# First-layer modulation tiles moved out of the mixer into the modulation stage and two norms

## What was changed

The modulation stage makes 28 tiles, in loads of 1, 1, 2, 4, 8 and 12 tiles, and turns no rows. The first norm makes 12 tiles behind its sums of squares, the second norm eight, one behind each chunk's transposes; both load theirs in three pieces and add the bias at the end of VectorE's list. In the first norm the mixer's first weights are asked for ahead of the tiles, and its four tables behind them, with a semaphore of their own. The mixer makes no tiles; each of its heads turns 13 units, the extra one between the backward and the forward pass. Layer 1 keeps its 48 tiles in the expert stage.

```diff
--- before.py
+++ after.py
 PAIRS = HEADS * TOPK
+MOD_TILES = (28, 12, 8, 48)
...
-TURN_MOD, TURN_GLA, TURN_ATT, TURN_OUT = 4, 12, 4, (16, 12)
+TURN_GLA, TURN_ATT, TURN_OUT = 12, 4, (16, 12)
...
+MIXER_AHEAD = 18600
...
         stages = [make(modulation)]
+        first = [sum(MOD_TILES[:n]) for n in range(4)]
         for layer, segs in ((0, (CTX, LAT)), (1, (LAT,))):
             project = make(project_out, a["gla_w_out"] if layer == 0 else a["diff_w_out"], segs[0][0], layer, segs)
             mixer = make(gla if layer == 0 else attention, project["ahead"])
             keys = make(product_keys, layer, segs)
-            stages += [make(norm, layer, B.gains[:, layer], 0, 1, (CTX, LAT), 0, mixer["ahead"]),
+            stages += [make(norm, layer, B.gains[:, layer], 0, 1, (CTX, LAT), 0, mixer["ahead"],
+                            (first[1], MOD_TILES[1]) if layer == 0 else None),
                        mixer, project,
-                       make(norm, layer, B.gains[:, 2 + layer], 3, 4, segs, SPARSE_TILES[layer], keys["ahead"]),
+                       make(norm, layer, B.gains[:, 2 + layer], 3, 4, segs, SPARSE_TILES[layer], keys["ahead"],
+                            (first[2], MOD_TILES[2]) if layer == 0 else None),
                        keys, make(peer, layer, segs)]
...
+class ModBatch:
+    def __init__(self, B, ar, first, count):
+        self.B, self.count = B, count
+        self.at = slice(first, first + count)
+        self.w = ar.take(count * C * P).rearrange("p (m c n) -> p m c n", m=count, c=C)
+        self.out = B.ps[:, 7, 0:2 * count].rearrange("p (m s) -> p m s", s=2)
+        self.ends = (2, 6, count)
+        self.landed, self.summed = [B.sem(f"tile_in{n}") for n in range(len(self.ends))], B.sem("summed")
+    def load(self, sp):
+        for n, end in enumerate(self.ends):
+            some = slice(self.ends[n - 1] if n else 0, end)
+            sp.dma_start(self.w[:, some].rearrange("p m c n -> p m (c n)"),
+                         self.B.a["w_mod"][self.at][some].rearrange("m p c n -> p m (c n)")).then_inc(self.landed[n], 16)
+    def multiply(self, pe, m):
+        if m == 0 or m in self.ends:
+            pe.wait_ge(self.landed[self.ends.index(m) + 1 if m else 0], 16)
+        for c in range(C):
+            mm = pe.matmul(self.out[:, m, :], self.w[:, m, c, :], self.B.cond[:, c, :], start=c == 0, stop=c == C - 1)
+        if m == self.count - 1:
+            mm.then_inc(self.summed, 1)
+    def add(self, dve):
+        dve.wait_ge(self.summed, 1)
+        dve.tensor_tensor(self.B.mod.rearrange("p l k c s -> p (l k c) s")[:, self.at, :], self.out,
+                          self.B.mod_bias[:, self.at].unsqueeze(2).to_broadcast([P, self.count, 2]), ALU.add)
...
 def modulation(B):
-    SIZES = (1, 1, 2, 4, 4, 4)
+    SIZES, N = (1, 1, 2, 4, 8, 12), MOD_TILES[0]
     FIRST = [sum(SIZES[:n]) for n in range(len(SIZES))]
     ar = Arena(B.mixer_arena)
     raw = ar.take(C * 2).rearrange("p (c s) -> p c s", s=2)
-    w = ar.take(2 * C * C * P).rearrange("p (m c n) -> p m c n", m=2 * C, c=C)
-    out = B.ps[:, 0, 0:4 * C].rearrange("p (m s) -> p m s", s=2)
+    w = ar.take(N * C * P).rearrange("p (m c n) -> p m c n", m=N, c=C)
+    out = B.ps[:, 0, 0:2 * N].rearrange("p (m s) -> p m s", s=2)
-    turner = RowTurner(B, 0, 0, TURN_MOD, [ar.take(2 * D) for _ in range(2)], [ar.take(D) for _ in range(4)])
 
     def sync(sp):
         sp.dma_start(raw, B.a["cond"]).then_inc(cond_in, 16)
@@ -402,15 +438,11 @@
                          ).then_inc(w_in[n], 16)
         for to, at in B.start_loads:
             sp.dma_start(to, at).then_inc(start_in, 16)
-        turner.begin(sp)
-        for n in range(turner.count):
-            turner.follow(sp, n)
-        turner.land(sp)
         sp.wait_ge(start_in, 16 * len(B.start_loads))
 
     def tensor(pe):
         pe.wait_ge(cond_ready, 1)
-        for m in range(2 * C):
+        for m in range(N):
             if m in FIRST:
                 pe.wait_ge(w_in[FIRST.index(m)], 16)
             for c in range(C):
@@ -422,19 +454,17 @@
         act.activation(B.cond, raw, ACT.Silu).then_inc(cond_ready, 1)
 
     def vector(dve):
-        for n in range(turner.count):
-            turner.turn(dve, n)
         dve.wait_ge(cond_in, 32)
         dve.wait_ge(summed, 1)
-        dve.tensor_tensor(B.mod.rearrange("p l k c s -> p (l k c) s")[:, 0:2 * C, :], out,
-                          B.mod_bias[:, 0:2 * C].unsqueeze(2).to_broadcast([P, 2 * C, 2]), ALU.add)
+        dve.tensor_tensor(B.mod.rearrange("p l k c s -> p (l k c) s")[:, 0:N, :], out,
+                          B.mod_bias[:, 0:N].unsqueeze(2).to_broadcast([P, N, 2]), ALU.add)
 
     return {"sync": sync, "tensor": tensor, "scalar": scalar, "vector": vector}
 
 
 
 
-def norm(B, layer, gain, shift, scale, segs, split=0, ahead=None):
+def norm(B, layer, gain, shift, scale, segs, split=0, ahead=(), tiles=None):
 
     dst = B.x
...
@@ -444,6 +474,9 @@
     sq = [ar.take(T) for _ in range(2)]
     ms, r, tmp = ar.take(T), ar.take(T), ar.take(T)
     factor = ar.take(C * 2).rearrange("p (c s) -> p c s", s=2)
+    if not split:
+        ar.at = MIXER_AHEAD
+    mod = ModBatch(B, ar, *tiles) if tiles else None
     used, squared, root, chain_s, scaled, shifted, high, low, row_mm, row_ev = (
         B.sem(x) for x in ("used", "squared", "root", "chain", "scaled", "shifted", "high", "low", "row_mm", "row_ev"))
     rows_at = t0 + n - split * P
@@ -473,6 +506,9 @@
                 mm = pe.matmul(B.ps[:, which, 0:m], B.ones[:, :], sq[c % 2][:, s0:s0 + m],
                                start=c == 0, stop=c == C - 1)
             mm.then_inc(used, 1)
+        if mod and not split:
+            for m in range(mod.count):
+                mod.multiply(pe, m)
         if split:
             for c in range(C):
                 pe.wait_ge(shifted, c + 1)
@@ -482,6 +518,8 @@
                     mm = pe.transpose(B.ps[:, 2 + c % 3, tile * P:tile * P + P],
                                       dst[:, c, rows_at + tile * P:rows_at + tile * P + P], B.ident[:, :])
                 mm.then_inc(row_mm, 1)
+                if mod:
+                    mod.multiply(pe, c)
 
     def vector(dve):
         chain = Chain(chain_s)
@@ -511,6 +549,8 @@
                 dve.wait_ge(row_mm, c + 1)
                 ins = dve.tensor_copy(dst[:, c, rows_at:t0 + n], B.ps[:, 2 + c % 3, 0:split * P])
                 ins.then_inc(row_ev, 1)
+        if mod:
+            mod.add(dve)
 
@@ -522,8 +562,12 @@
 
     def sync(sp):
-        if ahead:
-            ahead(sp)
+        for load in ahead[:1]:
+            load(sp)
+        if mod:
+            mod.load(sp)
+        for load in ahead[1:]:
+            load(sp)
 
     return {"sync": sync, "scalar": scalar, "tensor": tensor, "vector": vector}
...
     ps = B.ps
-    MOD = 4 * C // H
-    BESIDE = [range(MOD * s // CHUNKS, MOD * (s + 1) // CHUNKS) for s in range(CHUNKS)]
-    mod = ModTiles(B, (ar, ar), "mod", 2 * C, 1, ps[:, 7, 0:2 * MOD])
-
-    names = ("const_in", "w_in", "wv_in", "lo_mm", "lo_ev", "u_mm", "u_ev", "z_chain", "z_act", "la_ok", "passed",
+
...
     rows_in = B.h.rearrange("p c t -> p (c t)")
-    BEFORE = TURN_GLA
-    turner = RowTurner(B, 0, TURN_MOD, BEFORE + 2 * CHUNKS * H, [rows_in[:, s * 2 * D:s * 2 * D + 2 * D] for s in range(2)],
+    BEFORE, UNITS_OF_HEAD = TURN_GLA, 2 * CHUNKS + 1
+    turner = RowTurner(B, 0, 0, BEFORE + UNITS_OF_HEAD * H, [rows_in[:, s * 2 * D:s * 2 * D + 2 * D] for s in range(2)],
                        [rows_in[:, 4 * D + s * D:5 * D + s * D] for s in range(2)])
     hidden_in = B.sem("hidden_in")
 
@@ -628,15 +669,15 @@
         sp.dma_start(walpha[0:LOW], B.a["gla_w_alpha"]).then_inc(const_in, 16)
         weights(sp, 0)
         v_weights(sp, 0)
-        sp.dma_start(sums[0], B.a["range_sums"][0]).then_inc(const_in, 16)
-        sp.dma_start(sums[1], B.a["range_sums"][1]).then_inc(const_in, 16)
-        sp.dma_start(masks, B.a["gla_masks"]).then_inc(const_in, 16)
-        sp.dma_start(ngain, B.a["gla_norm_g"]).then_inc(const_in, 16)
+
+    def tables_ahead(sp):
+        sp.dma_start(sums[0], B.a["range_sums"][0]).then_inc(tables_in, 16)
+        sp.dma_start(sums[1], B.a["range_sums"][1]).then_inc(tables_in, 16)
+        sp.dma_start(masks, B.a["gla_masks"]).then_inc(tables_in, 16)
+        sp.dma_start(ngain, B.a["gla_norm_g"]).then_inc(tables_in, 16)
 
     def sync(sp):
         turner.begin(sp)
-        for m in range(2):
-            mod.load(sp, m, m)
         for n in range(6):
             turner.follow(sp, n)
         sp.wait_ge(u_mm, LAST_QKG + 1)
@@ -648,14 +689,11 @@
         for n in range(9, BEFORE):
             turner.follow(sp, n)
         for h in range(H):
-            at = BEFORE + 2 * CHUNKS * h
-            for s in range(CHUNKS):
-                for m in BESIDE[s]:
-                    if MOD * h + m + 2 < MOD * H:
-                        mod.load(sp, MOD * h + m + 2, m % 2)
+            at = BEFORE + UNITS_OF_HEAD * h
```

(39 more changed lines are left out.)

## The program it belongs to

```python
for i in range(2):
    # six vectors of 1024 for the latent tokens and six for the context tokens
    mod_l = split_cols(silu(c) @ w_mod[i] + b_mod[i], (1024,) * 6)
    mod_c = split_cols(silu(c_ctx) @ w_mod[i] + b_mod[i], (1024,) * 6)
    a = rmsnorm(h, norm1_g[i]) * (1 + mod[1]) + mod[0]
    o = gla_mixer(a) if i == 0 else diff_mixer(a)    # gated linear attention, 4 heads
    h = h + mod[2] * o
    f = rmsnorm(h, norm2_g[i]) * (1 + mod[4]) + mod[3]
    h = h + mod[5] * peer_ffn(f)    # 16384 experts, rows of peer_u and peer_v
```

## Where the time went without the edit

| | |
|---|---|
| time, median of 3 runs | 5116.07 us (5114.26 to 5117.12) |
| profiled execution, its own time | 5112.4 us |
| span of the profile | 5110.6 us |
| TensorE matmul busy | 4353.6 us (85%) |
| VectorE busy | 3399.7 us (67%) |
| ScalarE busy | 1214.6 us (24%) |
| stretch 5.50 to 20.00 us: PE busy, granted clock, DMA | 14.43 us, 1.00, 411 GB/s |
| stretch 20.00 to 40.00 us | 20.00 us, 1.00, 336 GB/s |
| stretch 64.50 to 100.00 us (first norm) | 13.41 us, 0.74, 157 GB/s |
| stretch 362.00 to 417.00 us (a backward pass) | 52.70 us, 0.87, 241 GB/s |

### Its profile

One profiled execution on the slowest core, in us unless ns is written; L12 is line 12 of the kernel. 1 busy time (PEld: TensorE's weight loads), 2 busy tenths in 40 slices (PEclk: granted clock), 3 DMA queues, 4 the chain that ended last, 5 costly groups with the idle time before them and its releaser, 6 DMA issues. The chain is left out here.

```text
span 5110.6 us, 54755 instructions
## 1 busy us (share of the span) xinstructions
PE 4353.6 (85%) x18847; PEld 2969.2 (58%) x18847; DVE 3399.7 (67%) x7418; ACT 1214.6 (24%) x2191; POOL 1823.0 (36%) x1652
## 2 busy tenths in 40 slices
PE   7899986693888799999999977886747778999997
PEld 5577664382555566667666644552533435666765
DVE  2366665578878777776777745664687775666665
ACT  2222311110444311111111122331213332222221
POOL 0022111022766555554555500000237774344331
PEclk9899978797999999999999989997878989999998
DMA  6967775612999999999999927667338999999995
GB/s 231 312 184 218 206 212 160 211 45 80 367 376 364 356 372 352 360 360 342 369 354 361 358 92 226 173 187 222 119 102 330 351 341 351 356 356 359 357 357 192
DMA packets 514328, 1407.98 MB, mean 276 GB/s; under 512 B 45693, under 2 KB 128637, under 8 KB 509215
## 3 DMA queue, kind: packets, MB, share of 16 engines
q1 hardware_dynamic: 329758, 733.60, 44.1%
q0 software_dynamic: 184320, 671.17, 34.6%
HBM read 1226.33 MB, written 178.26 MB: 275 GB/s over the span
## 5 line engine op out<-in xcount | busy, mean ns | idle before, releaser
L1723 POOL DMA_INDIRECT expert_rows<-u_rows,peer_arena x640 | 885.1, 1383 | 1274.5 <-DVE expert_rows L2025 1035.9
L1768 PE MATMUL ps<-part_arena,peer_part_arena 128*128 128x384 f32 (+1 forms) x4096 | 1035.4, 335 | 29.8 <-DVE peer_part_arena L2068 27.9
L2025 DVE SCALAR_TENSOR_TENSOR expert_rows<-expert_rows,mixer_in 128x1024 f32<-128x1024 f32 x640 | 761.7, 1223 | 139.2 <-DMA expert_rows<-u_rows,peer_arena 127.2
L1730 POOL DMA_INDIRECT expert_rows<-in_peer_v,peer_arena x640 | 730.6, 1142 | 196.0 <-issue 182.8
L1740 PE MATMUL ps<-expert_rows,peer_arena 128*128 128x512 f32 x1024 | 530.4, 669 | 294.8 <-DVE peer_arena L2033 284.4
L1768 PEld LDWEIGHTS ps<-part_arena,peer_part_arena 128*128 128x128 f32 x4096 | 699.0, 190 | 92.7 <-issue 77.9
L1777 PE MATMUL ps<-best,peer_arena 128*128 128x512 f32 x1540 | 685.3, 592 | 0.0
L1768 PE MATMUL ps<-mixer_in_parts,peer_part_arena 128*128 128x384 f32 (+1 forms) x2048 | 633.2, 309 | 0.0
L1740 PEld LDWEIGHTS ps<-expert_rows,peer_arena 128*128 128x128 f32 x1024 | 209.1, 214 | 560.8 <-issue 307.8
L2052 DVE SCALAR_TENSOR_TENSOR peer_arena<-expert_rows,peer_arena 128x1024 f32<-128x1024 f32 x381 | 489.7, 1285 | 30.2 <-DVE peer_arena L2052 1.9
L1777 PEld LDWEIGHTS ps<-best,peer_arena 128*128 128x128 f32 x1540 | 285.0, 189 | 296.0 <-issue 296.0
(11 more groups left out here) (270 smaller groups left out, 6199.8 us busy)
## 6 DMA issues: line engine op xcount, KB each, us to landing
peer_arena<-in_peer_u SPq DMA_DIRECT2D x256, 512.0 KB
best<-in_peer_v SPq DMA_DIRECT2D x154, 512.0 KB
mixer_arena<-in_peer_u SPq DMA_DIRECT2D x272, 256.0 KB, 7.8
u_rows<-mixer_arena SPq DMA_DIRECT2D x136, 512.0 KB, 6.6
hidden<-in_peer_u SPq DMA_DIRECT2D x240, 256.0 KB, 6.3
u_rows<-hidden SPq DMA_DIRECT2D x120, 512.0 KB, 5.1
gates<-peer_arena SPq DMA_DIRECT2D x20, 2048.0 KB
peer_arena<-in_peer_v SPq DMA_DIRECT2D x52, 512.0 KB
```

What stands on the lines that cost most here:

```text
L1723: pool.indirect_dma_start(u_ring[:, k % U_SLOTS, :], None, u_table, bass.IndirectOffsetOnAxis(u_index[s][:, m:m + 1], 0)).then_inc(u_row_i ...
L1730: pool.indirect_dma_start(v_ring[:, k % V_SLOTS, :], None, v_table, bass.IndirectOffsetOnAxis(v_index[s][:, m:m + 1], 0)).then_inc(v_row_i ...
L1768: mm = pe.matmul(ps[:, 6, 0:dense_tok], left[j % len(left)][:, c, :], right[:, c, :], start=at == 0, stop=at == len(todo) - 1)
L2025: dve.scalar_tensor_tensor(out=rows, in0=rows, scalar=1.0, in1=B.x[:, :, rows_at + s * P:rows_at + s * P + P], op0=ALU.mult, op1=ALU.mult, ...
```

## Measured

New time over old: 1.0061, so slower.

The changed kernel takes 5146.52 us, the median of four runs (5143.60 to 5151.85), against 5115.80 us for the kernel before: ratio 1.0061, 95% interval 1.0041 to 1.0082, 30.7 us slower. The profiled execution took 5151.85 us, the longest of the four, with a span of 5150.1 us.

A forecast was written before the change was run, and what follows sets the result against it. The prediction took TensorE to set the length of the modulation stage ahead of the mixer. Costs of +37, +18 and +12 us, together +67 us, less 42 us gained in the mixer, gave +25 us: 5141 us, range 5104 to 5166.

The forecast's parts named there:

- Modulation stage, forecast +37 us: Modulation stage: twelve more tiles at 3.42 us carry it to about 101 us, four turning units go; net +37 us.
- The pace of the tiles: Stages ahead of the mixer: moved tiles expected mostly at the slow 3.42 us each, not the mixer's 1.84 us.
- The strongest way to the other side: Tiles outside the mixer at 1.84 us, transfers bound modulation stage near 60 us: about 5070 us; chance of faster 0.2.
- First norm, forecast +18 us: First norm: twelve tiles behind the sums take 41 us slow, 22 us fast; mostly slow expected, loads arriving ahead: +18 us.
- Second norm, forecast +12 us: Second norm: eight tiles stand between the transposes, an estimated +12 us.
- Mixer, forecast -42 us: Mixer: loses 32 tiles, 77.7 us busy and 10.8 us of waiting; not all comes back, 42 us saved.
- The gain from the tiles: Mixer's backward passes without tiles: 10 to 13 us saved in each of three heads, 6 in the last.
- The extra unit of turned rows in each head: Mixer, each head: the extra turning unit should hide behind the level sums; no cost counted.

## Looking back

### Why the prediction was right, and which steps missed

The prediction was 5141 us, slower; measured were 5146.52 us. The main cause: the change moved 32 modulation tiles (eight products of a 128x128 weight block with a two-column operand each) out of the mixer into stages where TensorE has little or nothing to hide them behind. They run there mostly at the slower of two paces, and they made the three stages 71 us longer, while the mixer became 39 us shorter. With seven of the eight products of each moved tile left out and every transfer kept, the same three stages were 69.7 us shorter than in the changed kernel, and the kernel took 5076.03 us, 38.6 us less than the kernel before beside it. The costs came nearly as forecast. That the mixer's gain did too is luck: two of its steps missed, in opposite directions.

- **Modulation stage, forecast +37 us.** Measured +37.2 us. Twelve tiles at 3.42 us, less the tail of turned rows (background work on VectorE with its reads and stores) that used to end the stage. That TensorE and not the transfers sets its length was forecast and holds: TensorE was busy for 95.50 of 95.50 us and the transfers for 45% of that time.
- **The pace of the tiles.** The forecast took 3.42 us a tile from the stage before and not the mixer's 1.84 us. That held: 3.42 us there, 3.43 us in most of the first norm, 3.41 us in the second. The granted clock was 0.50 in those parts of the norms at 0.213 us an instruction, and the modulation stage had the same 0.213 us. With four products of 128x512 added to each tile of that stage, the narrow ones fell to 0.09 us an instruction. The slow pace is TensorE's clock at its lower level (1.2 GHz of 1.2 and 2.4). The Trainium skill, page "TensorE: Matmul & The Clock Gate", section "Part 1: The HAM clock gate", says that "the default state is throttled, and activity releases the throttle"; the trace with the four added products agrees, with 2.05 us for a wide product at the stage's start and 1.10 us from 10 us on. The changed kernel's trace also shows that an engine busy without a gap on two-column products stayed slow for 95 us.
- **The strongest way to the other side**, tiles at 1.84 us and a modulation stage bounded by transfers, did not come: TensorE's last tile of the stage ended at 101.18 us, 41 us later than that.
- **First norm, forecast +18 us.** Measured +19.2 us. Two tiles ran at 1.87 us behind the sums of squares, the rest at the slow pace. That the weights would arrive ahead of them was not so: TensorE waited 0.42 us and 2.59 us for them.
- **Second norm, forecast +12 us.** Measured +14.9 us: a chunk took 3.94 us instead of 1.45 us, and only 0.59 us of each chunk had been free.
- **Mixer, forecast -42 us.** Measured -39.1 us, by two steps that missed.
  - The gain from the tiles was sized too small. Forecast were 10 to 13 us saved in each of three heads and 6 us in the last; the four backward passes became 15.8, 13.5, 14.1 and 12.9 us shorter, 56 us together.
  - The extra unit of turned rows in each head was to hide behind the level sums, the products that open the forward part, at no cost. It did not: in the second head it waited 4.11 us for a store to free its buffer, VectorE reached the forward step late, and TensorE stood for 6.99 us. The four first forward steps became 22 us longer. With the four units put back into the modulation stage, and so none between the two passes, these steps took about 18 us again, the mixer 693.4 us instead of 713.6 us and the kernel 5126.97 us. So the removal of the tiles is worth about 59 us in the mixer (752.7 to 693.4 us), of the 88 us that they had taken there, and the extra units gave 20 us of that back.

The stages' sum is +27.3 us and the median moved by 30.7 us. The 3.4 us between them are not traced to a cause; they are less than the spread of one later stage with unchanged code, the expert gathers, which took 514.8 to 524.3 us in the six traces.

### What to carry to other kernels

Work that fills the gaps of a busy engine is partly hidden where it stands: the mixer gave back 59 of the 88 us that the tiles had taken. Moved to a stage that the same engine already paces, it is paid in full, as the 12 tiles in the modulation stage were, and at the pace that the engine has in that stage, so the price is to be read there and not where the work came from. Ahead of moving a unit of background work to a seam between two phases, look at what it waits for (here a store that frees its buffer), not only at its own 2.5 us, and at the idle time that the change leaves there (0.55 us without the unit, where it had been 5.00 us). When a stage has room on an engine, as VectorE had in the longer modulation stage, the units are better left there: with them back the same change lost 12 us instead of 31 us.

### What was not expected of the hardware

More work in the modulation stage took less time: with four products of 128x512 added to each tile the kernel took 5198.93 us, with two 5243.00 us, since only with four did TensorE come to its faster pace (5.2 us a tile with four, 6.83 us with two). Each of the two kernels was run once, but their traces differ by 42.9 us at the end of this stage alone. The granted clock read 1.00 over the first 100 us at both paces, and 0.50 at the slow pace later, so in the first stage the level had to be read from the spacing of the instructions.
